# S5 output powers placed behind the convolution in a hybrid decoder step

**Trace summary.** How to read it: one execution, slowest core, us unless ns; L and a number is a source line. 1 busy time by engine, 2 the same in 40 slices (tenths; PEclk the granted TensorE clock), 3 DMA queues, 4 the chain that set the end, 5 groups by cost and what they waited for, 6 DMA issues and landing times.

```text
span 1411.9 us, 22559 instructions
## 1 busy us (share of the span) xinstructions
PE 1283.2 (91%) x8926; PEld 1246.3 (88%) x8926; DVE 990.1 (70%) x1312; ACT 679.6 (48%) x782; POOL 64.1 (5%) x117
## 2 busy tenths in 40 slices
PE   4785789999999999879788999999999999999995
PEld 3774788999999999879688899999999999999995
DVE  6799862366655555578986236667988888898886
ACT  4255122344544244335532234456676767765763
POOL 2000400100100000000030010000000000000000
PEclk9898789999999999999898999989999999999998
DMA  6320492544645345223258254455987997987891
GB/s 221 109 90 31 113 189 72 154 144 151 224 147 185 117 149 183 87 81 133 76 114 187 68 154 149 144 211 210 337 324 280 337 338 267 348 339 287 319 331 48
DMA packets 47468, 262.78 MB, mean 186 GB/s; under 512 B 6049, under 2 KB 6625, under 8 KB 34833
## 3 DMA queue, kind: packets, MB, share of 16 engines
q1 hardware_dynamic: 42048, 243.55, 49.3%
q0 software_dynamic: 4752, 15.37, 5.9%
q10 hardware_dynamic: 576, 2.62, 0.5%
HBM read 255.89 MB, written 5.62 MB: 185 GB/s over the span
## 4 chain that ended last, share of the span: by engine, by line
PE 67%; DVE 21%; issue 7%; ACT 3%; DMA 2%; DVEq 0%; ACTq 0%; POOLq 0%
PE bank L1921 21%; PE bank L1922 19%; PE bank L1923 19%; DVE w_lo L1133 3%; DVE mw_lo L1139 2%; ACT mw_hi L798 1%; PE bank L2174 1%; PE bank L1912 1%; DMA raw<-w_in_in 1%; DVE x L1815 1%; PE bank L2043 1%; PE s_bank L2043 1%; DVE cross L1370 1%; DVE cross L1375 1%; ACT w_hi L791 1%
## 5 line engine op out<-in xcount | busy, mean ns | idle before, releaser
L1139 DVE TENSOR_TENSOR mw_lo<-mraw,mw_hi 128x2816 fp32r<-128x2816 f32 x96 | 295.9, 3089 | 41.1 <-ACT mw_hi L798 40.6
L1921 PE MATMUL bank<-hn_hi,w_hi 128*128 128x320 f32 x656 | 220.2, 336 | 52.5 <-DVE w_lo L1133 40.7
L798 ACT ACTIVATE mw_hi<-mraw 128x2816 fp32r<-128x2816 f32 x96 | 245.7, 2559 | 17.9 <-PE bank L1923 16.5
L1922 PE MATMUL bank<-hn_lo,w_hi 128*128 128x320 f32 x656 | 212.2, 324 | 0.0
L1923 PE MATMUL bank<-hn_hi,w_lo 128*128 128x320 f32 x656 | 211.5, 322 | 0.0
L1133 DVE TENSOR_TENSOR w_lo<-raw,w_hi 128x1024 fp32r<-128x1024 f32 x128 | 154.6, 1224 | 53.4 <-ACT w_hi L791 50.1
L1921 PEld LDWEIGHTS bank<-hn_hi,w_hi 128*128 128x128 f32 x656 | 131.6, 201 | 60.4 <-DVE w_lo L1133 45.0
L1921 PE MATMUL bank<-mw_hi,x_hi 128*128 128x352 f32 x512 | 168.3, 329 | 4.8 <-DVE x_lo L1756 3.0
L791 ACT ACTIVATE w_hi<-raw 128x1024 fp32r<-128x1024 f32 x128 | 132.8, 1052 | 68.1 <-PE bank L1923 48.5
L1923 PE MATMUL bank<-mw_hi,x_lo 128*128 128x352 f32 x512 | 165.3, 323 | 0.0
L1922 PE MATMUL bank<-mw_lo,x_hi 128*128 128x352 f32 x512 | 164.9, 322 | 0.0
(11 more groups left out here) (455 smaller groups left out, 2785.8 us busy)
## 6 DMA issues: line engine op xcount, KB each, us to landing
mraw<-w_moe_in SPq DMA_DIRECT2D x96, 1408.0 KB, 7.9
raw<-w_in_in SPq DMA_DIRECT2D x88, 512.0 KB, 4.0
uraw<-w_gu_in SPq DMA_DIRECT2D x44, 512.0 KB, 3.8
raw<-w_br_in SPq DMA_DIRECT2D x24, 512.0 KB, 3.8
uraw<-w_dn_in SPq DMA_DIRECT2D x16, 704.0 KB, 4.0
raw<-w_wo_in SPq DMA_DIRECT2D x16, 512.0 KB, 3.8
toep<-k_scratch POOLq DMA_DIRECT2D x16, 256.0 KB, 11.3
pl<-pl_in POOLq DMA_DIRECT2D x2, 1840.0 KB, 8.4
```

The source lines that it names most:

```text
L798: act.activation(mw_hi[c % MSPLIT][:, :], mraw[slot][:, :], ACT.Copy).then_inc(hi_ready, 1)
L1139: dve.tensor_tensor(mw_lo[c % MSPLIT][:, :], mraw[c % MRAW][:, :], mw_hi[c % MSPLIT][:, :].bitcast(F32), ALU.subtract).then_inc(lo_ready, 1)
L1921: pe.matmul(out, w_h[k], x_h[k], start=start and k == 0, stop=False)
L1922: pe.matmul(out, w_h[k], x_l[k], start=False, stop=False)
```

**Timings so far.**

| | us |
|---|---|
| three runs, median (lowest, highest) | 1411.43 (1410.66, 1412.85) |
| profiled execution | 1413.68 |
| its span | 1411.9 |
| TensorE busy | 1283.2 (91%) |
| VectorE busy | 990.1 (70%) |
| ScalarE busy | 679.6 (48%) |
| chain that ended last, TensorE / VectorE / ScalarE | 67% / 21% / 3% |

**Reference program.**

```python
proj = h @ w_in
ua, va, xb, gb, uc, gl = jnp.split(proj, [o1, o2, o3, o4, o5], axis=-1)
va = _layernorm(jax.nn.gelu(va), a_ln_g, a_ln_b)
ya = jax.nn.gelu(ua) * _chunk_spatial_gate(va, a_ws, a_bs)
xc, conv_new = _causal_dwconv(xb, conv_buf, b_conv_w, b_conv_b)
hs, h_last = _rg_lru(xc, lru_h, b_wa, b_ba, b_wx, b_bx, b_lam)
yb = hs.astype(h.dtype) * jax.nn.gelu(gb)
ys, s_re, s_im = _s5(uc, s5_re, s5_im, c_lam_re, c_lam_im, c_log_dt, c_b_re, c_b_im, c_c_re, c_c_im, c_d)
...
# _s5: x_t = a_bar x_(t-1) + b_bar u_t;  y = Re(C x) + D u
```

**Modification.** In each layer, the first half of the output powers leaves its place ahead of branch A's layer normalisation. It is called in slot 1, behind the convolution of slot 0, where the second half stood; the second half is called in slot 2. The arguments name the chunks that are split between the operations of the powers: 9 and 10 before for the first half, now 16; 16 before for the second half, now 17. Chunk 10 and those below it are now split in a call of their own, ahead of chunks 11 and 12. In layer 0 the rotations of `turns` stand behind the second half in slot 2.

```diff
@@ -1413,7 +1413,7 @@
                     else:
                         dve.bn_aggr(mv[0:w, b], bnst[0:w, b]).then_inc(var_ready, 1)
-                output_powers(0, (9, 10))
+                split(l, 10)
                 split(l, 12)
                 dve.wait_ge(std_ready, l + 1)
                 dve.wait_ge(ln_loaded, 32 * (l + 1))
@@ -1587,8 +1587,8 @@
                     if s > 8 and s % 2 and s < SLOT_N - 1:
                         split(l, upto((s - 8) // 8, s % 8) + 1)
-                    if s == 1:
-                        output_powers(1, (16, 16))
+                    if s in (1, 2):
+                        output_powers(s - 1, (15 + s, 15 + s))
                     if s == 2 and l == 0:
                         turns(lambda w: None)
                         router_low()
```

**Outcome.** Run time went up by 0.8%.

The kernel after takes 1423.34 us (median of four runs, 1421.57 to 1424.33) against 1411.82 us before (four runs). The ratio is 1.008, with a 95% interval of 1.0063 to 1.0098: it became slower by 11.5 us. The busy times hardly moved: VectorE 990.2 us (990.1 before), TensorE 1279.1 us (1283.2 before). The profiled execution of after took 1422.51 us with a span of 1420.7 us. TensorE's mean granted clock was 0.953 of full speed in both profiled executions.

What follows compares the result with a forecast made beforehand. The prediction took VectorE to set the pace where the change acts, with no work removed. It added 4.9 us for each layer to 1411.4, giving 1421.2, and predicted 1421.0 us, range 1415.0 to 1424.5.

Steps and rivals of the forecast that it cites:

- the mechanism that was forecast: Ahead of branch A's normalisation: VectorE idles where the powers hid the wait, and their 8.1 us come back later.
- the normalisation would begin near 83.4 us: Layer 0, branch A: without the powers the normalisation begins between 82.2 and 85.0, say 83.4, instead of 86.67, gaining 3.3 us.
- the mixing of layer 0 would begin 4.9 us later: Layer 0, branch A's mixing on VectorE: stands 4.9 us later, as the moved powers' 8.1 us come back.
- layer 1 would cost 4.9 us: Layer 1, awaited matrix from the powers: 4.9 us later plus 1.2 us for split 17; 4.9 counted, some may be absorbed.
- the sum would be about 1421 us: Whole kernel: 1411.4 + 4.9 + 4.9 = 1421.2 us, predicted as 1421.0 us; slower had chance 0.82.
- The way to the other side: Second xb product's 1.41 us hold carried through both layers, VectorE fills its gaps: 1408.6 us; faster by over 0.2% had 0.08.
- TensorE's wait for the kernel matrix: Both layers: TensorE waits 5.0 us for the second half of the output powers; the moved first half stays ahead of it.

**Why the prediction was right.**

The main cause: the output powers were VectorE's work during a wait that it can't avoid. Ahead of branch A's normalisation VectorE needs the high parts of chunks 11 and 12 and ScalarE's root, which come at the pace of TensorE's xb products, one in 3.5 us. With the powers moved away VectorE idles 1.94 + 2.29 + 0.38 = 4.61 us there in layer 0 and 4.62 us in layer 1, 9.2 us together, and does the moved work later, where it sets the pace. With the vacated place filled by the second half of the input powers and the output powers left behind the convolution, the idle time was gone and the kernel took 1414.23 us instead of 1423.34 us: 9.1 of the 11.5 us hang on the gap. This is the mechanism that was forecast.

- That the normalisation would begin near 83.4 us instead of 86.67, and gain 3.3 us: it began at 82.89 and gained 3.78 us. The second xb product, forecast to end near 79.9 us, ended by 79.67, when its eviction started. The upper bound, 85.0, is that end plus the 5.1 us from it to the reciprocal in the kernel before; the prediction gives no sum for the lower bound, 82.2, nor for 83.4 between them.
- That the mixing of layer 0 would begin 4.9 us later: from the statistics to the mixing it was 75.74 us before and 80.62 us after, 4.88 us more. With the change in layer 0 alone the kernel took 1416.65 us, 4.3 us more than before, so this term of the sum was a little large, though inside the interval (2.8 to 6.2 us). In the traces 1.5 us of it comes back in the dense layer, where TensorE's clock was higher (last section).
- That layer 1 would cost 4.9 us, with the 1.2 us of split 17 (the low part of chunk 17, which VectorE now makes between the operations of the powers) left out since some might be absorbed: this term was sized too small. The stretch from the statistics to the end of the powers grew by 6.38 us, and with the change in layer 1 alone the kernel took 1417.86 us, 5.5 us more. With the second half of the output powers alone moved to slot 2, so that split 17 lies inside it, that stretch grew by 1.14 us and the kernel took 1413.93 us, 1.6 us more (interval 0 to 2.7 us): the stretch absorbs nothing of the split, because TensorE stands at the matrix while VectorE does it.
- That the sum would be about 1421 us: measured 1423.34 us. The two terms, 4.9 + 4.9 = 9.8 us, have the very sum that the layers cost alone, 4.3 + 5.5 us; that one was 0.6 us too large by the medians and the other 0.6 us too small is luck. The whole change costs 1.7 us more than the two layers, and no run shows why; it is inside the intervals.
- The way to the other side, that the hold of 1.41 us on the second xb product was worth something: the hold went, as the second xb eviction at 79.67 instead of 81.55 shows, but TensorE had to wait for VectorE further on in any case, 15.0 us at the matrix and 13.8 us at the mixing. In the kernel before that eviction reads:

```profile
81.55 0.39 ACT L893 ACTIVATE xbuf<-bank 128x256 f32<-128x256 f32 x1 [2.80 <-PE bank L1923]
```

TensorE's wait for the kernel matrix that it makes of the output powers was named in the prediction as what the path goes through. Its place was right, its length says nothing of the price: it rose from 10.1 to 29.6 us over both layers in the kernel after, and was still 25.6 us with the gap filled, where most of the time was back. There TensorE mostly arrived earlier: in layer 1 it waited from 692.20 to 705.16 us, and in the kernel before from 699.78 to 704.81 us.

**What to carry to other kernels.**

Before moving work of a busy engine out of a place, look for the waits that it covers there: take it out of the timeline on paper, let the operations behind it slide forward until each meets what it needs, and count what stays empty. That gap is the price, if the engine sets the pace where the work lands. In this case the growing wait of another engine was no measure of the cost; compare the stretch of the pacing engine between two fixed points.

**What the runs showed of the hardware.**

TensorE's granted clock changed one stretch of the traces by 1.5 us. Between two equal points of the dense layer (VectorE's L1728 at 380.18 and L1737 at 482.91 before, 384.39 and 485.60 after) the kernel before took 102.73 us and the kernel after 101.21 us, though the change touches nothing there. It is no chance of one execution: the same stretch took 102.75 us with the gap filled, 102.74 us with the second half of the output powers alone moved and 102.73 us with the change in layer 1 alone, but 101.21 us with the change in layer 0 alone. So in six traces it was shorter just where layer 0 has the gap. The table of stretches of the kernel before (us, busy us and instructions of PE, PEld, DVE, ACT and POOL, granted clock, DMA share, GB/s):

```profile
380.18:400.00 19.82, 19.68 (x124) 19.68 (x125) 11.13 (x16) 7.64 (x12) 1.94 (x2) 0.91 0.50 160
382.00:384.00 2.00, 2.00 (x10) 2.00 (x9) 0.24 (x1) 1.72 (x3) 0.12 (x1) 0.50 0.87 258
```

And the kernel after, then the kernel with the change in layer 0 alone:

```profile
384.39:404.20 19.81, 19.66 (x134) 19.67 (x135) 12.27 (x18) 8.52 (x12) 1.94 (x2) 1.00 0.51 165
385.55:405.36 19.81, 19.68 (x134) 19.68 (x135) 12.26 (x18) 8.52 (x12) 1.93 (x2) 1.00 0.53 164
```

The first stretch had a mean granted clock of 0.91 before, and between 382 and 384 us it was 0.50 (1.2 GHz); after, it was 1.00 (2.4 GHz): 124 matmuls against 134 in 19.8 us, with TensorE equally busy. Before the drop TensorE had been idle for 2.52 us, until 380.32 us, and it was idle for 2.51 us at the same place in the kernel after, where no drop followed; why it came only in the one case no run shows. It does not explain that the two profiled spans differ by 8.8 us and the medians by 11.5 us: the profiled execution of before was 1.9 us above the median of its runs, and that of after 0.8 us below.
